# Three of the modulation's eight partial sums go from VectorE to ScalarE and GpSimd, and the gated unit and the folds change their places

## The chip, the cores and the metric

The kernel runs on one core of a Trainium2 chip. The metric is the device time of one launch in microseconds (us), taken as the median of several runs. The program is one straight list of instructions for each engine; the engines meet only at semaphores.

## The reference

Two transformer-like blocks are applied to one sequence of 256 tokens with 2048 features, all in float32. What matters here is the first block: its modulation, and the places where the modulation is used.

```python
mod = c_act @ w_ada[l] + b_ada[l]                       # one row of 2048 times 2048 x 12288
sh1, sc1, g1, sh2, sc2, g2 = [m[:, None, :] for m in jnp.split(mod, N_MOD, axis=-1)]
h = rms_norm(x, norm_mix_g[l]) * (1.0 + sc1) + sh1
proj = h @ w_in[l]
...
y = jax.nn.gelu(y).astype(u.dtype)                      # end of the state space branch
return y * jax.nn.sigmoid(y @ w_glu + b_glu)            # the gated unit
...
merged = (jax.nn.sigmoid(ga) * (y_ssm @ w_proj_ssm[l])
          + jax.nn.sigmoid(gb) * (y_att @ w_proj_attn[l]))
x = x + g1 * (merged @ w_out[l])
h2 = rms_norm(x, norm_mlp_g[l]) * (1.0 + sc2) + sh2
x = x + g2 * (jnp.square(jax.nn.relu(h2 @ w_ff1[l])) @ w_ff2[l])
```

## The kernel before

**Units.** Every weight matrix is cut into units of 128 partitions x 1024 float32 (512 KB): 984 of them, numbered by `n`, which is also called a tick. A product of float32 accuracy is made of three passes: the weight is split into a rounded part `whi` and the rest `wlo`. For each unit SyncE issues the load (L597), ScalarE writes `whi` (L2530), VectorE writes `wlo` as `raw - whi` (L2014), and TensorE does 24 products of 256 columns (L1036 to L1038), 12 of 512 columns (L1065 to L1067), or 16 of both kinds (L1049, L1053). Units of one output block form a panel. Around the change the panels are: `k` 0 (units 88 to 95), `v` 0 (96 to 103), `q` 1, `k` 1, `v` 1 (104 to 127), `glu` 0 and 1 (128 to 135), `ps` (136 to 151, the projection of the state space branch), `pa` (152 to 167), `w_out` (168 to 199), then the first `ff1`.

**Order.** Each engine walks over the ticks in the function `woven`: at each tick first `main(n)`, then the generators that have been started by `side(n)`, each up to its next `yield`. `main(n)` of ScalarE and VectorE prepares the units listed from after unit n+2 up to unit n+3 (`LOOK` is 3). There are four `whi`/`wlo` buffers, so ScalarE can't write the one of unit n+3 before TensorE is through with unit n-1.

**Raw buffers.** A loaded unit lies in one of four `raw` buffers, or, for units from 97 to 440, in one of two more in `F`: six in all. `place_of` gives each load the buffer that was given out longest ago. The load waits until what the buffer held has been read (`consumed`), and SyncE issues all loads in the order of the list.

**Modulation.** Two of its six parts are made at the start on TensorE. The other four are eight groups of 1024 columns, each of 16 loads of 512 KB (kind `acc` in the list of units). VectorE adds them up in `aacc`, one instruction for each load: `aacc = raw * cact[kt] + aacc` (L2003; L2000 for the first of a group). When a group is full, its sum over the partitions is taken: VectorE transposes 32x32 blocks and reduces (`folding`, L1426 and L1430, started at the group's closing tick), TensorE multiplies with `same` (L730), VectorE adds the bias (L1437). `ADAP` gives the pace: a list of pairs (unit, loads issued by then), with linear steps between. After a full group no `acc` load comes until the group's closing tick has passed (`resume`).

**Attention heads.** The eight heads of the first block are woven in at `HEAD_TICK`: TensorE makes scores, five ticks later transposes, two later the values; VectorE and ScalarE do the softmax between (L1502 to L1516 on VectorE). The second four heads start 2, 3, 4 and 11 ticks after the end of `v` 1.

**Gated unit.** When panel `glu` p is complete, ScalarE takes the tanh of four tiles (L2261), VectorE makes two halves of two instructions each (L1535 adds the two parts of `yg`, both in SBUF; L1537 multiplies), ScalarE rounds each half (L2268), and VectorE writes the rest (L1541), which is what TensorE waits for ahead of the units of `ps`: units 136 and 137 need p = 0, unit 138 on needs p = 1. For p = 0 these steps are set apart by `yield`s.

**GpSimd** has elementwise work of its own in the state space scan (L2771 to L2776, up to tick 90), then issues a few loads (`bias_loads`, `second_loads`), and has three multiplications at the end of the kernel (L2813).

## Time and profile before

| | us |
|---|---|
| median of 3 runs | 2991.28 (2989.44 to 2992.94) |
| the profiled execution | 2991.54 |
| span of its trace | 2990.2 |
| TensorE busy | 2930.2 (98%) |
| TensorE weight loads busy | 2496.6 |
| VectorE busy | 2011.6 (67%) |
| ScalarE busy | 1378.1 (46%) |
| GpSimd busy | 240.3 (8%) |

Times within the trace count from its first instruction. "Idle" of an engine is time in which it had no instruction running. Several VectorE instructions in a row overlap by some 0.1 us in the trace, so that the busy time of a stretch is a little less than the sum of its instructions.

### The profile page before, as it was taken

Reading aid. Unit: us, or ns where it says so; the run is one execution under the profiler, and the core shown is the slowest. Engines: PE = TensorE matmul, PEld = TensorE weight load, DVE = VectorE, ACT = ScalarE, POOL = GpSimd, SP = SyncE. Lnnn points to the kernel's source line nnn. Section 1 sums busy time; section 2 is a strip of 40 time slices with the busy share of each in tenths; the row PEclk is TensorE's granted clock in tenths of the full one; section 3 lists DMA queues with packets and bytes.
Section 4 is the critical chain, followed back from the end, with each engine's and each line's share of the span. In section 5 each row is a group of like instructions: output and inputs, shape, how many; then the busy total and the mean of one; then the engine's idle time right before and its main releaser. Section 6 shows DMA issues by size and latency. Waiting matters only on the chain.

```text
span 2990.2 us, 41690 instructions
## 1 busy us (share of the span) xinstructions
PE 2930.2 (98%) x16819; PEld 2496.6 (83%) x16819; DVE 2011.6 (67%) x2360; ACT 1378.1 (46%) x1688; POOL 240.3 (8%) x256
## 2 busy tenths in 40 slices
PE   6999999999999999999999999999999999999999
PEld 3788889788888888888989987778888888888887
DVE  5489878997767655556888776674546645555555
ACT  3343344444544434344566655554445444444443
POOL 6835510000000000000000000000000000000000
PEclk9999999999999999999999999999999999999999
DMA  9967688896787766665556565456555666666664
GB/s 351 330 213 211 208 292 298 301 320 206 230 264 253 238 190 188 197 184 176 173 169 194 179 190 155 155 159 194 188 191 169 191 187 188 194 190 190 189 192 163
DMA packets 303518, 631.64 MB, mean 211 GB/s; under 512 B 21872, under 2 KB 26384, under 8 KB 302752
## 3 DMA queue, kind: packets, MB, share of 16 engines
q1 hardware_dynamic: 298496, 618.74, 65.5%
q10 hardware_dynamic: 2800, 5.33, 0.5%
q0 software_dynamic: 2032, 4.90, 0.5%
q8 instruction: 136, 2.23, 0.3%
q14 instruction: 54, 0.44, 0.0%
HBM read 624.68 MB, written 4.21 MB: 210 GB/s over the span
## 4 chain that ended last, share of the span: by engine, by line
PE 85%; DVE 8%; DMA 4%; issue 2%; ACT 2%; ACTq 0%; DVEq 0%
PE PS L1065 16%; PE PS L1067 16%; PE PS L1066 16%; PE PS L1049 15%; PE PS L1053 8%; PE PS L1036 3%; PE PS L1037 3%; PE PS L1038 3%; DVE wlo L2014 2%; DMA raw<-in_w_ada 1%; DVE aacc L2003 1%; ACT whi L2530 1%; DMA raw<-in_w_in 1%; PE PS L693 1%; PE PS L826 1%
## 5 line engine op out<-in xcount | busy, mean ns | idle before, releaser
L2014 DVE TENSOR_TENSOR wlo<-raw,whi 128x1024 fp32r<-128x1024 f32 x857 | 1069.5, 1253 | 741.1 <-ACT whi L2530 740.6
L2530 ACT ACTIVATE whi<-raw 128x1024 fp32r<-128x1024 f32 x857 | 903.9, 1059 | 1058.9 <-PE PS L1067 607.7
L1065 PE MATMUL PS<-whi,R 128*128 128x512 f32 x2256 | 891.6, 395 | 7.8 <-DVE R L1541 5.4
L1066 PE MATMUL PS<-whi,R 128*128 128x512 f32 x2256 | 880.4, 390 | 0.0
L1067 PE MATMUL PS<-wlo,R 128*128 128x512 f32 x2256 | 880.2, 390 | 0.0
L1049 PE MATMUL PS<-R,whi 128*128 128x512 f32 x2048 | 515.1, 394 | 6.0 <-DVE R L1651 5.3
L1065 PEld LDWEIGHTS PS<-whi,R 128*128 128x128 f32 x2256 | 424.2, 188 | 107.8 <-issue 8.0
L1067 PEld LDWEIGHTS PS<-wlo,R 128*128 128x128 f32 x2256 | 424.1, 188 | 89.8
L1066 PEld LDWEIGHTS PS<-whi,R 128*128 128x128 f32 x2256 | 424.5, 188 | 85.3 <-issue 0.7
L1049 PEld LDWEIGHTS PS<-R,whi 128*128 128x128 f32 x2048 | 370.2, 190 | 73.1 <-issue 6.7
L1036 PE MATMUL PS<-R,whi 128*128 128x256 f32 x1280 | 368.0, 287 | 6.3 <-DVE wlo L2014 5.1
L1037 PE MATMUL PS<-R,whi 128*128 128x256 f32 x1280 | 363.3, 284 | 0.0
L1038 PE MATMUL PS<-R,wlo 128*128 128x256 f32 x1280 | 363.3, 284 | 0.0
L1053 PEld LDWEIGHTS PS<-R,wlo 128*128 128x128 f32 x2048 | 280.3, 191 | 20.1
L1053 PE MATMUL PS<-R,wlo 128*128 128x256 f32 x2048 | 286.4, 283 | 0.0
L1036 PEld LDWEIGHTS PS<-R,whi 128*128 128x128 f32 x1280 | 246.3, 192 | 14.1 <-DVE wlo L2014 8.4
L1037 PEld LDWEIGHTS PS<-R,whi 128*128 128x128 f32 x1280 | 246.4, 192 | 0.2
L1038 PEld LDWEIGHTS PS<-R,wlo 128*128 128x128 f32 x1280 | 246.3, 192 | 0.0
L2014 DVE TENSOR_TENSOR wlo<-F,whi 128x1024 fp32r<-128x1024 f32 x127 | 157.3, 1241 | 109.0 <-ACT whi L2530 108.8
L2530 ACT ACTIVATE whi<-F 128x1024 fp32r<-128x1024 f32 x127 | 134.6, 1060 | 176.2 <-PE PS L1067 60.4
L2805 POOL DMA_DIRECT2D F<-in_norm_mlp_post x1 | 0.5, 533 | 1635.7 <-ACT F L2483 1635.7
L2003 DVE SCALAR_TENSOR_TENSOR aacc<-raw,der,aacc 128x1024 f32<-128x1024 f32 x91 | 123.9, 1361 | 0.9 <-DMA raw<-in_w_ada 0.2
(432 smaller groups left out, 1757.6 us busy)
## 6 DMA issues: line engine op xcount, KB each, us to landing
raw<-in_w_in SPq DMA_DIRECT2D x275, 512.0 KB, 4.3
raw<-in_w_ff SPq DMA_DIRECT2D x175, 512.0 KB, 4.4
raw<-in_w_ada SPq DMA_DIRECT2D x136, 512.0 KB, 5.2
raw<-in_w_mlp_up SPq DMA_DIRECT2D x128, 512.0 KB, 3.8
raw<-in_w_mlp_down SPq DMA_DIRECT2D x128, 512.0 KB, 4.5
F<-in_w_ff SPq DMA_DIRECT2D x81, 512.0 KB, 4.4
F<-in_w_ada SPq DMA_DIRECT2D x56, 512.0 KB, 6.2
raw<-in_w_out SPq DMA_DIRECT2D x53, 512.0 KB, 4.6
```

The source lines that it names most:

```text
L693: t = pe.matmul(PS[o:o + 1, row_bank[q], g * T:g * T + T], cact[:, kt:kt + 1], words(j)[:, part * T:part * T + T], start=(n % 32 == 0), st ...
L1036: pe.matmul(o, whi[:, s, c:c + P], x.operand.hi(k), start=first, stop=False, skip_group_check=True)
L1037: pe.matmul(o, whi[:, s, c:c + P], x.operand.lo(k), start=False, stop=False, skip_group_check=True)
L1038: t = pe.matmul(o, wlo[:, s, c:c + P], x.operand.hi(k), start=False, stop=end, skip_group_check=True)
L1049: pe.matmul(PS[:, bank, :].rearrange("p (h n) -> p h n", h=2), whi[:, s, c:c + P], x.operand.both(k), start=(k == 0), stop=(k == 2 * x.uni ...
L1053: t = pe.matmul(PS[:, bank, 0:T], wlo[:, s, c:c + P], x.operand.hi(k), start=False, stop=(k == 2 * x.units - 1), skip_group_check=True)
L1065: pe.matmul(o, hi, whi[:, s, w], start=first, stop=False)
L1066: pe.matmul(o, lo, whi[:, s, w], start=False, stop=False)
L1067: t = pe.matmul(o, hi, wlo[:, s, w], start=False, stop=end)
L2003: v.scalar_tensor_tensor(a, r, cact[:, kt:kt + 1], a, ALU.mult, ALU.add).then_inc(acc_done, 1)
L2014: v.tensor_tensor(wlo[:, i % SPN, :], words(j), whi[:, i % SPN, :].bitcast(F32), ALU.subtract).then_inc(lo_done, 1)
L2530: a.activation(whi[:, i % SPN, :], words(j), ACT.Copy).then_inc(hi_done, 1)
```

## The change

1. Groups 1, 3 and 5 of the eight (`ACC_ON`) become loads of kind `pacc`: ScalarE multiplies the loaded words in place by `cact[kt]`, GpSimd adds them to `aacc2`, an accumulator of its own in `F`. VectorE keeps five groups.
2. Each kind has its own pace: `ADAP` for VectorE's groups, `ADAP_POOL` for the others. `resume` now holds back only after the first group.
3. A fold (transpose and reduce) runs at the tick of its group's last load (three ticks later for GpSimd's groups), ahead of the closing tick; the rest of the closing stays there.
4. The `yield` between the two halves of the gated unit 0 on VectorE is taken away.
5. The heads 5, 6 and 7 start 7, 11 and 14 ticks after the end of `v` 1 and no longer 3, 4 and 11.
6. GpSimd's second loads of `x` are issued at ticks 138, 146, 156 and 166 and no longer all queued at the end of `v` 1.
7. Some semaphores are merged.

```diff
-ADAP = ((20, 0), (78, 16), (84, 21), (101, 29), (185, 96), (207, 96), (300, 128))
+ADAP = ((20, 0), (78, 16), (84, 17), (174, 48), (207, 48), (300, 80))
+ADAP_POOL = ((92, 0), (116, 16), (150, 32), (182, 48))
+ACC_ON = ("v", "g", "v", "g", "v", "g", "v", "v")
...
+    aacc2 = fv(X2 + 2048, 1024)
...
-        late = int(np.interp(n, xs_, ys_)) - 128 + len(extra)
-        for e in range(min(1 if late < 4 else 2, late) if n >= resume else 0):
-            units.append(extra.pop(0))
-            if len(extra) % 16 == 0:
-                closes.append(close_at(n - LOOK + 1 + LAG))
-                resume = closes[-1][0] + LOOK + 1
-                break
-    assert not extra
+        for on, left in extra.items():
+            points, total = schedule[on]
+            late = int(np.interp(n, *zip(*points))) - total + len(left)
+            for e in range(min(1 if late < 4 else 2, late) if n >= resume or on == "g" else 0):
+                units.append(left.pop(0))
+                if len(left) % 16 == 0:
+                    if on == "v" and not resume:
+                        resume = close_at(n - LOOK + 1 + LAG)[0] + LOOK + 1
+                    break
...
+    fold_at = [acc_tick[u] + (0 if u[0] == "acc" else 3) for u in last_of]
+    fold_tick = {t: g for g, t in enumerate(fold_at) if g}
+    closes = [close_at(t + LAG) for t in fold_at]
...
-    HEAD_TICK = [end_of["v", i] + t for i in range(2) for t in (2, 3, 4, 11)]
+    HEAD_TICK = [end_of["v", i] + t for i in range(2) for t in ((2, 3, 4, 11), (2, 7, 11, 14))[i]]
...
             for half in range(2):
-                if half and p == 0:
-                    yield
                 f = full[:, half * 512:half * 512 + 512]
...
+                elif units[j][0] == "pacc":
+                    i = units[j][1]
+                    a.wait_ge(*landed(j))
+                    a.activation(words(j), words(j), ACT.Copy, scale=cact[:, i % 16:i % 16 + 1]).then_inc(pacc_scaled, 1)
...
-        def second_loads():
+        def second_load(p, heads, n):
 
             g.wait_ge(x_saved, 16)
-            for p, heads, n in ((0, 4, 138), (2, 4, 146), (1, 8, 156), (3, 8, 166)):
-                g.wait_ge(ya_ready, heads)
-                g.wait_ge(unit_done, n)
-                g.dma_start(fv(XR + 1024 * p, 1024), scr_x[:, 1024 * p:1024 * p + 1024]).then_inc(x2_in[p], 16)
+            g.wait_ge(ya_ready, heads)
+            g.wait_ge(unit_done, n)
+            g.dma_start(fv(XR + 1024 * p, 1024), scr_x[:, 1024 * p:1024 * p + 1024]).then_inc(x2_in[p], 16)
...
+        def partial_sum(idx, j):
+            i, kt = idx // 16, idx % 16
+            g.wait_ge(pacc_scaled, idx + 1)
+            if kt == 0:
+                g.wait_ge(y_done, 16)
+                if i:
+                    g.wait_ge(*freed_by("g", i))
+                g.tensor_copy(aacc2, words(j)).then_inc(pacc_done, 1)
+            else:
+                g.wait_ge(pacc_done, idx)
+                g.tensor_tensor(aacc2, aacc2, words(j), ALU.add).then_inc(pacc_done, 1)
```

## Rows read from the trace of the kernel before

**Rows 1.** The page: busy us, share of the span, instructions of each engine

```profile
PE 2930.2 (98%) x16819; PEld 2496.6 (83%) x16819; DVE 2011.6 (67%) x2360; ACT 1378.1 (46%) x1688; POOL 240.3 (8%) x256
```

**Rows 2.** Who TensorE waited for, whole span: total us, times, longest us

```profile
PE PS L1065 <- DVE R L1541: 5.4, 1, 5.4
PE PS L1049 <- DVE R L1651: 5.3, 1, 5.3
PE PS L1036 <- DVE wlo L2014: 5.1, 7, 1.1
```

**Rows 3.** Windows: length, busy us (x instructions) of each engine, clock, DMA share, GB/s

```profile
170.00:390.00 220.00, 217.56 (x1491) 181.82 (x1491) 202.68 (x269) 82.23 (x94) 113.58 (x66) 1.00 0.68 203
390.00:503.70 113.70, 113.38 (x768) 102.40 (x767) 86.44 (x105) 53.53 (x76) 5.34 (x10) 1.00 0.90 311
503.70:585.60 81.90, 76.54 (x433) 67.00 (x432) 74.96 (x101) 37.40 (x61) 1.07 (x2) 0.96 0.82 279
585.60:683.00 97.40, 94.96 (x612) 85.63 (x612) 90.53 (x84) 37.22 (x37) 3.17 (x6) 1.00 0.93 329
```

**Rows 4.** Timeline of VectorE and ScalarE around the gated unit

```profile
523.11 0.68 DVE L1535 TENSOR_TENSOR F<-R 128x512 f32<-128x512 f32 x1
...
528.47 0.68 DVE L1535 TENSOR_TENSOR F<-R 128x512 f32<-128x512 f32 x1
...
533.50 1.22 DVE L1541 SCALAR_TENSOR_TENSOR R<-PS,R 128x1024 fp32r<-128x1024 f32 x1
...
516.72 1.54 ACT L2261 ACTIVATE PS<-PS,der 128x256 f32<-128x256 f32 x4 [0.27 <-PE PS L1038]
```

**Rows 5.** Windows around TensorE's stop: engines as in rows 3, TensorE first

```profile
530.00:532.00 2.00, 0.00 (x0) 0.00 (x0) 1.07 (x1) 2.00 (x6) 0.00 (x0) 1.00 0.65 239
...
534.00:536.00 2.00, 1.13 (x3) 0.97 (x4) 1.96 (x5) 1.46 (x5) 0.00 (x0) 0.50 0.62 195
...
538.00:540.00 2.00, 2.00 (x8) 1.65 (x7) 1.90 (x4) 0.60 (x1) 0.00 (x0) 0.73 0.85 261
```

**Rows 6.** Windows with a shorter stop: engines as in rows 3

```profile
2250.00:2300.00 50.00, 46.72 (x272) 40.68 (x271) 32.25 (x53) 26.57 (x40) 0.53 (x1) 1.00 0.57 174
```

**Rows 7.** Windows of L2003 alone: VectorE busy us (x), clock, DMA share, GB/s

```profile
390.00:503.70 113.70, 29.41 (x23) 1.00 0.90 311
503.70:585.60 81.90, 23.50 (x19) 0.96 0.82 279
585.60:683.00 97.40, 32.89 (x27) 1.00 0.93 329
```

**Rows 8.** Timeline of VectorE, then of GpSimd, in the state space scan

```profile
207.85 1.22 DVE L2014 TENSOR_TENSOR wlo<-raw,whi 128x1024 fp32r<-128x1024 f32 x1
208.99 2.33 DVE L2003 SCALAR_TENSOR_TENSOR aacc<-raw,der,aacc 128x1024 f32<-128x1024 f32 x1
...
207.91 2.33 POOL L2773 TENSOR_TENSOR F<-F 128x512 f32<-128x512 f32 x1
```

**Rows 9.** Single lines of GpSimd and VectorE: duration ns min/median/max, first and last start

```profile
L2773 POOL TENSOR_TENSOR F<-F x16: 1276/2260/2330, 180.4 to 381.4; 128x512 f32<-128x512 f32 x16
...
L2813 POOL TENSOR_TENSOR F<-F x3: 2397/2397/2399, 2920.4 to 2963.9; 128x1024 f32<-128x1024 f32 x3
...
L2014 DVE TENSOR_TENSOR wlo<-raw,whi x130: 1215/1226/1227, 758.9 to 1291.9; 128x1024 fp32r<-128x1024 f32 x130
```

**Rows 10.** Groups by line: count | busy us, mean ns of one | idle before

```profile
L2014 DVE TENSOR_TENSOR wlo<-raw,whi 128x1024 fp32r<-128x1024 f32 x857 | 1069.5, 1253 | 741.1 <-ACT whi L2530 740.6
L2003 DVE SCALAR_TENSOR_TENSOR aacc<-raw,der,aacc 128x1024 f32<-128x1024 f32 x91 | 123.9, 1361 | 0.9 <-DMA raw<-in_w_ada 0.2
L2530 ACT ACTIVATE whi<-raw 128x1024 fp32r<-128x1024 f32 x857 | 903.9, 1059 | 1058.9 <-PE PS L1067 607.7 <-PE PS L1053 223.6 <-DMA raw<-in_w_in 86.6
```

**Rows 11.** Who waited for whom from 585 to 684

```profile
ACT whi L2530 <- DMA raw<-in_w_out: 23.1, 9, 4.2
```

**Rows 12.** DMA issues from 562 to 707: count, KB, median us to landing

```profile
raw<-in_w_ada SPq DMA_DIRECT2D x22, 512.0 KB, 5.9
```

More of the change, by code:

```diff
@@ L490, in program @@
     NSTART = len(units)
-    extra = [("acc", 16 * n + kt, 1, ada_src(g, q, kt)) for n, (g, q) in enumerate(acc_groups) for kt in range(16)]
+    ordinal = [ACC_ON[:n].count(on) for n, on in enumerate(ACC_ON)]
+    extra = {on: [(kind, 16 * ordinal[n] + kt, 1, ada_src(*acc_groups[n], kt)) for n in range(8) if ACC_ON[n] == on for kt in range(16)]
+             for on, kind in (("v", "acc"), ("g", "pacc"))}
+    schedule = {"v": (ADAP, len(extra["v"])), "g": (ADAP_POOL, len(extra["g"]))}
     def close_at(n):
@@ L501, in close_at @@
             n += 1
-    xs_, ys_ = zip(*ADAP)
-    resume, closes = 0, []
+    resume = 0
     for n in range(NEARLY, NW):
         units.append(weight_unit(n))
-        late = int(np.interp(n, xs_, ys_)) - 128 + len(extra)
-        for e in range(min(1 if late < 4 else 2, late) if n >= resume else 0):
-            units.append(extra.pop(0))
-            if len(extra) % 16 == 0:
-                closes.append(close_at(n - LOOK + 1 + LAG))
-                resume = closes[-1][0] + LOOK + 1
-                break
-    assert not extra
+        for on, left in extra.items():
[7 more added lines that the diff above has]
+                    break
+    assert not any(extra.values())
     at_unit = {u[1]: j for j, u in enumerate(units) if u[0] == "w"}
@@ L530, in prepared @@
         return range(first, at_unit[min(n + LOOK, NW - 1)] + 1)
-    acc_tick = {units[j][1]: n for n in TICKS for j in prepared(n) if units[j][0] == "acc"}
-    close_tick = [n for n, bank in closes]
-    assert all(acc_tick[16 * g + 15] < close_tick[g] for g in range(8))
-    close_bank = [bank for n, bank in closes]
+    acc_tick = {units[j][:2]: n for n in TICKS for j in prepared(n) if units[j][0] in ("acc", "pacc")}
+    last_of = [("acc" if on == "v" else "pacc", 16 * ordinal[n] + 15) for n, on in enumerate(ACC_ON)]
+    fold_at = [acc_tick[u] + (0 if u[0] == "acc" else 3) for u in last_of]
+    fold_tick = {t: g for g, t in enumerate(fold_at) if g}
+    closes = [close_at(t + LAG) for t in fold_at]
+    close_tick, close_bank = [n for n, bank in closes], [bank for n, bank in closes]
+    assert len(fold_tick) == 7 and all(fold_at[g] < close_tick[g] for g in range(8))
+    assert all(close_tick[g] + 2 < fold_at[g + 1] for g in range(7))
     row_bank, row_close_bank = (0, 7), (2, 5)
@@ L580, in consumed, with summed, freed_by @@
         kind, n = units[j][0], units[j][1]
-        return {"w": lo_done, "acc": acc_done, "row": row_done}[kind], n + 1
+        return {"w": lo_done, "acc": acc_done, "pacc": pacc_done, "row": row_done}[kind], n + 1
+    def summed(g):
+        return {"acc": acc_done, "pacc": pacc_done}[last_of[g][0]], last_of[g][1] + 1
     def landed(j):
         return raw_in[slot(j)], 16 * (nth[j] + 1)
+    def freed_by(on, i):
+        return acc_folded, [g for g in range(8) if ACC_ON[g] == on][i - 1]
     def modacc_at(g, q):
@@ L1420, in folding @@
         def folding(g):
-            o = acc_groups[g][0] * 16 + acc_groups[g][1] * 8
-            bank = close_bank[g]
             v.wait_ge(y_done, 16)
-            v.wait_ge(acc_done, 16 * g + 16)
-            v.transpose(turned32, aacc[:, :]).then_inc(v_own, 1)
+            v.wait_ge(*summed(g))
+            v.transpose(turned32, aacc[:, :] if ACC_ON[g] == "v" else aacc2).then_inc(v_own, 1)
             v.wait_ge(v_own, vt.one())
@@ L2032, in side @@
                 if n == t:
-                    new.append(folding(g) if g else modulation(g))
+                    new.append(folded_added(g) if g else modulation(g))
+            if n in fold_tick:
+                folding(fold_tick[n])
             if n in ROW_CLOSE:
@@ L2814, in scaled_o @@
             yield
+        def partial_sum(idx, j):
[9 more added lines that the diff above has]
+                g.tensor_tensor(aacc2, aacc2, words(j), ALU.add).then_inc(pacc_done, 1)
         def main(n):
-            return
+            for j in prepared(n):
+                if units[j][0] == "pacc":
+                    partial_sum(units[j][1], j)
         def side(n):
@@ L2827, in side @@
                 bias_loads()
-            if n == end_of["v", 1]:
-                second_loads()
+            for p, heads, t in ((0, 4, 138), (2, 4, 146), (1, 8, 156), (3, 8, 166)):
+                if n == t:
+                    second_load(p, heads, t)
             if n == end_of["w_out", 3]:
```

28 lines of the change are left out of this document (16 added, 12 removed).

## Prediction

> **What bounds the kernel now.** I read the page first, for each engine's share of the span. TensorE is busy for 2930.2 of 2990.2 us, and VectorE for two thirds [rows 1]. So no offloading can pay by its own size; it pays only where it shortens a time in which TensorE stands still. The second view was therefore the list of TensorE's waits. It is short: 5.4 us once for the last step of the gated unit (L1541), 5.3 us once for the second norm (L1651), and 5.1 us in seven pieces for a `wlo` of L1036 [rows 2]. The third view, the windows, puts them into time. I found the window edges by counting products for each unit: unit 92 starts near 390, the gated unit's first panel (128) at 503.7, `pa` (152) at 585.6, unit 184 at 683. In these three windows TensorE was idle for 0.3, 5.4 and 2.4 us [rows 3]. VectorE was busy for 76%, 92% and 93% of them, far above its mean, and the DMA share is 0.82 to 0.93. So the middle of the first block is the one place where TensorE, VectorE and DMA are all nearly full, and the change touches nothing outside it except the order of some heads. The loads after unit 184 keep their old pace in the new list (48 of 80 instead of 96 of 128 issued at unit 185, the same slope after 207).
>
> **The stall at the gated unit.** TensorE finishes panel `glu` 0 at 516.7, where ScalarE's tanh starts. VectorE makes the first half at 523.11, the second only at 528.47, one tick later because of the `yield`, and L1541 only at 533.50 [rows 4]. TensorE is through with `glu` 1 at 529.2 (counted), has nothing to do until 534.7, and then runs at a granted clock of 0.50, which is the 1.2 GHz level, until about 539.4 [rows 5]. In 4.7 us at half clock it does 2.35 us of work. The stall thus costs 5.4 + 2.35 = 7.7 us. A window with 3.3 us of idle time in all keeps the clock at 1.00 [rows 6], so what is left of the stall should cost only its own length.
>
> **The change, part by part.**
>
> *Gated unit, less `yield`.* Both halves now come in tick 132 and L1541 in tick 133. From 523.1, the four half instructions take 4 x 0.7 = 2.8 us, then ScalarE rounds (0.6), VectorE does one `wlo` (1.2) and L1541 (1.2). That gives 528 to 529 even if VectorE isn't earlier than before, against TensorE's need at 529.2, or about 528 because one head's products have moved out of this stretch. VectorE will be earlier: ticks 128 to 133 had seven `acc` instructions and have two, and the heads' softmax moves out of them. I take this stall as gone. If GpSimd holds up the two L1535, each by a whole addition of 2.4 us, 2.8 us of it stay.
>
> What is late next is the same chain for p = 1, needed by unit 138. From TensorE's end of unit 135 it takes tanh 1.54, halves 2.8, rounding 0.6, L1541 1.2: 6.2 us with 0.1 for handing on [rows 4]. TensorE has two units and a head's values until then. A unit of 12 products takes 2.7 us (spacing of 0.227 us in the trace), so 5.4 + 0.9 = 6.3 us. Before, the half clock covered this. Now it is even: I take 0.5 us, between 0 and 2.4.
>
> *VectorE's relief.* The new list gives VectorE 12, 8 and 8 `acc` instructions in the three windows, where it did 23, 19 and 27 [rows 7]. Next to each other they take 1.2 us each (1.28 with an overlap of 0.08). Off come 13.2, 13.2 and 22.8 us, and 73.2, 61.8 and 67.7 us are left of 113.7, 81.9 and 97.4.
>
> *GpSimd's additions.* 22, 11 and 15 of the 48 lie in the three windows. The nearest row is L2813, also a two-input operation of 1024 columns: 2.397 us, the same in all three instances [rows 9]. 48 x 2.4 = 115 us on an engine that is idle there. GpSimd is no bound by itself: one addition comes about every two ticks, 5.4 us.
>
> *What they do to VectorE.* In the scan both engines work at once. At 207.91 L2773 starts while L2014 runs and takes 2.33 us, though it can take 1.28. L2003 starts at 208.99 behind it and takes 2.33 us, and ends 1.1 us after L2773's end [rows 8, 9]. Each waits for the whole of the other. Over the kernel L2014 is 27 ns longer than alone (1253 against 1226) on 857 instances, and L2003 82 ns longer (1361 against 29.41/23 = 1279) on 91 [rows 7, 9, 10]: 23.1 + 7.5 = 30.6 us. GpSimd's scan holds 32 x 1.28 and 32 x about 0.64 us (half the columns) = 61.4 us. So VectorE loses at most 0.5 us for each us that GpSimd works, a bit less as the tables before the scan have a part in it. I take 0.45; the ends are 0 and 1. With it VectorE loses 23.8, 11.9 and 16.2 us in the three windows, about what it gained (51.9 against 49.2). VectorE's sums are 97, 73.7 and 83.9 us against 113.7, 74.2 (81.9 less 7.7) and 97.4. The middle window is full. VectorE enters it some 5 us ahead of TensorE (the `wlo` of unit 128 was ready 5.7 us early), so I put only 0.7 us of new waits there (0 to 4).
>
> The Trainium skill (SBUF — State Buffer, section Who interferes with whom) says the same and more sharply: a VectorE instruction with two SBUF inputs and a GpSimd instruction that reads SBUF exclude each other for the whole instruction, and the second fully blocks. By that rule the tanh and PSUM steps (L1537, L1541) are free of it, only L1535, L2014 and L2003 pay, and the row above agrees. It speaks against this change; its extreme is the first rival below.
>
> *ScalarE's scaling.* 48 x 1.06 = 51 us [rows 10] in 293 us, where ScalarE is busy for 128 [rows 3]. It has room. But it goes in order: a scaling waits behind the hand-over of the `whi` before it.
>
> *Buffers and DMA.* A `pacc` load holds its raw buffer longer than an `acc`: scaling 1.06, addition 2.4 and waiting about 1.0 (L2773's growth), against 1.2, so 3.3 us more. The DMA has to bring 70 loads in the first window (36 units, 12, 22), 43 in the second and 55 in the third, where it was 59, 43 and 59. The old third window shows what this does: ScalarE waited for loads in most units [rows 11], a load took 5.9 us to land [rows 12], DMA share 0.93, and TensorE lost 2.4 us, 2.5%. The first window goes to 70 loads in 113.7 us, 323 GB/s, the same rate; at 2.5% it would lose 2.8 us where it lost 0.3. With the spare lead of 5 us there I take 1.5 (between -0.3 and 4). In the third window there are four loads fewer, but each buffer is held longer: six buffers give 97.4 x 6 / 55 = 10.6 us per load instead of 9.9, and 15/55 x 3.3 + 0.3 for blocked `wlo` = 1.2 us of that go. It comes out 0.5 us short in 10.6. As the lead absorbs most of it, I take 0.5 us worse than now, between -2.4 (all idle time gone) and 4.6.
>
> *Folds, heads, second loads.* The fold's 2.4 us on VectorE are the same work a few ticks earlier, in a tick with no special need. If it is short, a `wlo` is late by 2.4 us, which the lead covers outside the middle window. For GpSimd's groups VectorE waits for GpSimd; three ticks (8 us) cover an addition of at most 3.5 us. The wait for `unit_done` in `second_load` has only GpSimd's additions of the next ticks behind it, and these need the same point in time through ScalarE anyway: 0. The last head ends at tick 150, before `pa` (152): 0.
>
> **Sum.** -7.7 + 0.5 + 0.7 + 1.5 + 0.5 = -4.5. The profiled execution is 2991.5 us, 0.3 above the median: 2987.0 us. The most that the change can take is all of TensorE's idle time in the windows with the half clock, 0.3 + 7.7 + 2.4 = 10.4 us: 2981. The stall of 5.3 us at L1651 stays, since its chain lies behind unit 199.
>
> **The rivals.**
>
> *VectorE becomes the bound through GpSimd (slower).* If nearly each addition holds up a VectorE instruction for its full length, VectorE's sum in the three windows is 202.7 + 115.2 f, f being the lost share. It exceeds the 293.0 us of the windows from f = 0.78 on. At f = 0.9 it is 306.4, or 13 us more: 3004. At f = 1 3015. For it: from 585 on VectorE has little work that reads PSUM between its `wlo`, and a long hold is more likely to meet the next one. Against it: f was at most 0.5 at a higher VectorE load (92%). With late buffers as a help to it, f = 0.7 would already do. Chance 0.15, with 0.05 for a milder slow case near 2999 from buffers alone (4.0 + 4.6 in the windows, and the chain for p = 1 with 2.4, in full, and some of the old stall left).
>
> *Everything works (clearly faster).* The lead covers the blocking and the loads, as TensorE's idle time of 0.3 us in the first window shows it can. Then -7.7 stays, and up to 2 us of the third window's idle time go: 2981 to 2984. Chance 0.25.
>
> *The stall moves but doesn't shrink.* The chain for p = 0 is done in time, but the loads behind it are not: SyncE issues in order, and the buffers held through the chain come free only when it ends. TensorE would lose some 5 us at units 139 to 145, without the half clock if in pieces: -7.7 + 5 + 2.7 for the rest = 0: 2989 to 2993. Chance 0.15. That the change does not do what it says (VectorE still doing all eight groups) is excluded by the diff.
>
> **How the numbers follow.** The forecast, 2984 to 2989.5, gets 0.40. A measurement can tell about 0.2% here, 6 us, so the bounds are 2985.3 and 2997.3. The lower third of the forecast's case (0.13) and the clear gain (0.25) are faster: 0.38. The rest of the forecast (0.27) and the moved stall (0.15) are same: 0.42. Slower: 0.20. Leaving out 0.1 at either side the range goes from 2981.5 to 3003.
>
> **What would show it.** In the new trace: no wait of TensorE for L1541 above 2.8 us, and clock 1.00 between 500 and 560; L2014 in 400 to 700 at a mean of about 1.5 us with maxima near 3.6 (1.22 + 2.4); `aacc2` additions between 2.4 and 3.6 us; ScalarE waiting for loads already from 400 on. The sum is wrong if TensorE's waits for `wlo` between 390 and 683 exceed 6 us, or if the DMA share falls in the windows while ScalarE waits.

## The result, and the profile after

The changed kernel takes 3003.74 us (median of 5 runs, 3001.39 to 3005.75), the kernel before 2991.28 (2989.44 to 2993.27). The ratio is 1.0040, with a 95% interval of 1.0030 to 1.0051: **12.5 us slower, or 0.4%**. The forecast was 2987.0, and its range ended at 3003.0.

The page after, busy time of each engine. It answers to [rows 1]: GpSimd has 119 us more, ScalarE 53 us more, but VectorE, which gave three groups away, is as busy as before.

```profile
PE 2934.0 (98%) x16819; PEld 2498.8 (83%) x16819; DVE 2013.4 (67%) x2312; ACT 1431.4 (48%) x1736; POOL 359.5 (12%) x304
```

The windows after between the same units as in [rows 3] (92, 128, 152 and 184), again with PE, PEld, DVE, ACT, POOL, then clock, DMA share and GB/s:

```profile
388.80:507.90 119.10, 115.58 (x769) 103.60 (x768) 95.31 (x88) 73.48 (x93) 59.68 (x31) 0.99 0.89 312
507.90:588.50 80.60, 75.93 (x431) 66.72 (x431) 72.55 (x84) 48.78 (x73) 28.74 (x13) 0.96 0.85 294
588.50:697.40 108.90, 99.01 (x614) 87.84 (x613) 92.28 (x73) 57.05 (x54) 41.99 (x22) 0.97 0.84 287
```

The first column carries the result. The same work took 113.7, 81.9 and 97.4 us; it now takes 5.4 more, 1.3 less and 11.5 more (15.6 in all, with edges counted to some tenths; the profiled execution's span is 14.2 longer, 3004.4 us). TensorE is idle for 3.5, 4.7 and 9.9 us (length less busy time), 18.1 in all where it was 8.1, and the granted clock is below 1.00 in all three windows. Outside them the traces hardly differ: the stretch before unit 92 is 1.2 us shorter than before, the one behind unit 184 is 0.2 us shorter. VectorE fills 80%, 90% and 85% of its windows, so it is not full, and the DMA share fell in the third from 0.93 to 0.84.

TensorE's waits after, from 388 to 700: total us, times, longest. The `wlo` of L2034 are those of L2014 before, L1084 and L1055 are L1065 and L1036, and L1561 is L1541.

```profile
PE PS L1084 <- DVE wlo L2034: 8.0, 4, 3.5
PE PS L1084 <- DVE R L1561: 4.7, 1, 4.7
PE PS L1055 <- DVE wlo L2034: 2.7, 4, 1.4
```

Before, the stretch had 5.4 us for L1541 and some 2 us for `wlo`. The gated unit's wait for p = 0 is gone; the 4.7 us are a new wait for p = 1 that stands in its place. And 10.7 us for `wlo` came along. The first of these waits starts at 404.6 and lasts 3.1 us, the longest starts at 596.7 and lasts 3.5 us, and the others are pieces of 0.6 to 1.4 us from 634 on.

VectorE's groups after, from 400 to 700: count, busy us, mean ns of one. In [rows 10] `wlo` has a mean of 1253 ns over the kernel.

```profile
L2034 DVE TENSOR_TENSOR wlo<-raw,whi 128x1024 fp32r<-128x1024 f32 x59 | 108.5, 1849 | 26.1 <-ACT whi L2552 25.7
L2034 DVE TENSOR_TENSOR wlo<-F,whi 128x1024 fp32r<-128x1024 f32 x31 | 46.8, 1517 | 6.9 <-ACT whi L2552 6.9
L1596 DVE TENSOR_TENSOR F<-F 128x1024 f32<-128x1024 f32 x4 | 7.4, 1859 | 0.1
L1537 DVE TENSOR_SCALAR F<-F 128x256 f32<-128x256 f32 x8 | 6.4, 799 | 0.3
```

GpSimd's additions and ScalarE's scaling after, single lines: ns min/median/max, first and last start.

```profile
L2851 POOL TENSOR_TENSOR F<-F,raw x30: 2375/2415/3196, 399.9 to 686.0; 128x1024 f32<-128x1024 f32 x30
L2556 ACT ACTIVATE raw<-raw,der x33: 1132/1151/1164, 388.0 to 684.8; 128x1024 f32<-128x1024 f32 x33
```

The instructions cost what was forecast (2.4 us, and 1.15 where 1.06 was taken). What they do to the others is the question.

SyncE's waits after, from 380 to 700: which reader of a raw buffer it waited for before it could issue the next load.

```profile
SPq L616 <- DVE wlo L2034: 101.9, 91, 4.2
SPq L616 <- POOL F L2851: 80.7, 35, 7.6
SPq L616 <- DVE aacc L2023: 42.0, 27, 4.8
SPq L616 <- POOL F L2848: 23.6, 3, 11.0
```

The last line is the copy that opens a group of GpSimd: three of them stopped all loads for 23.6 us, one for 11.0. The reason stands in two pieces of timeline. First GpSimd around the first copy, then SyncE's issues next to it:

```profile
393.40 0.59 POOL L2810 DMA_DIRECT2D F<-in_c_same  x1 [9.75 <-PE PS L811]
393.98 0.54 POOL L2811 DMA_DIRECT2D F<-in_c_flip  x1
394.50 4.24 POOL L2814 DMA_DIRECT2D F<-scr_b  x8
398.73 1.06 POOL L2848 COPY F<-raw 128x1024 f32<-128x1024 f32 x1
399.94 2.39 POOL L2851 TENSOR_TENSOR F<-F,raw 128x1024 f32<-128x1024 f32 x1 [0.15 <-POOL F L2848]
```

```profile
388.46 0.37 SPq L616 DMA_DIRECT2D raw<-in_w_in  x1
399.81 0.34 SPq L616 DMA_DIRECT2D raw<-in_w_ada  x1
```

The ten bias loads stand ahead of the copy on GpSimd's queue and wait until 393.4 for a point of TensorE (L811). The copy's buffer is the next to be given out, so no load of 512 KB is issued for 11 us. The third group starts late for another reason: its copy needs the fold of the group before.

```profile
594.67 1.03 POOL L2848 COPY F<-raw 128x1024 f32<-128x1024 f32 x1 [12.39 <-DVE F L1447]
```

TensorE's wait of 3.5 us starts 1.0 us behind the end of this copy.

Last, the gated unit p = 1 after, on VectorE. TensorE is through with `glu` 1 at 532.8.

```profile
532.83 2.59 DVE L2034 TENSOR_TENSOR wlo<-raw,whi 128x1024 fp32r<-128x1024 f32 x1 [0.39 <-ACT whi L2552]
535.35 1.27 DVE L2023 SCALAR_TENSOR_TENSOR aacc<-raw,der,aacc 128x1024 f32<-128x1024 f32 x1
536.54 1.21 DVE L2034 TENSOR_TENSOR wlo<-F,whi 128x1024 fp32r<-128x1024 f32 x1
537.68 0.41 DVE L1524 SCALAR_TENSOR_TENSOR F<-PS,F 128x256 f32<-128x256 f32 x1
538.73 0.67 DVE L1555 TENSOR_TENSOR F<-R 128x512 f32<-128x512 f32 x1
542.26 1.23 DVE L1561 SCALAR_TENSOR_TENSOR R<-PS,R 128x1024 fp32r<-128x1024 f32 x1 [0.66 <-ACT R L2290]
```

ScalarE's tanh ran only from 534.0 to 535.6, behind a scaling, two `whi` and a head's copy. VectorE then had two `wlo`, an `acc` and a head's step in front; the first `wlo` took 2.59 us where 1.22 is usual. From 532.8 to the end of L1561 the chain took 10.7 us.

### The profile page after: what moved, and what is told of

Read it like the earlier page. It is cut to its first block, busy times and chain, and to the rows that moved or that the text cites. A ratio compares the mean times of both kernels' runs of the same rounds, so it can differ in the third digit from the quotient of the medians.

```text
span 3004.4 us, 41739 instructions
## 1 busy us (share of the span) xinstructions
PE 2934.0 (98%) x16819; PEld 2498.8 (83%) x16819; DVE 2013.4 (67%) x2312; ACT 1431.4 (48%) x1736; POOL 359.5 (12%) x304
## 4 chain that ended last, share of the span: by engine, by line
PE 85%; DVE 7%; DMA 4%; issue 1%; ACT 1%; POOL 0%; SPq 0%; ACTq 0%; DVEq 0%; POOLq 0%
PE PS L1068 16%; PE PS L1084 16%; PE PS L1085 15%; PE PS L1086 15%; PE PS L1072 8%; PE PS L1055 4%; PE PS L1057 4%; PE PS L1056 4%; DVE wlo L2034 3%; DMA raw<-in_w_ada 2%; DMA raw<-in_w_in 1%; ACT whi L2552 1%; DMA raw<-in_w_proj_attn 1%; DVE aacc L2023 1%; PE PS L845 1%
## 5 line engine op out<-in xcount | busy, mean ns | idle before, releaser
L2034 DVE TENSOR_TENSOR wlo<-raw,whi 128x1024 fp32r<-128x1024 f32 x858 | 1106.3, 1295 | 758.1 <-ACT whi L2552 757.4
L1084 PE MATMUL PS<-whi,R 128*128 128x512 f32 x2256 | 893.5, 396 | 15.7 <-DVE wlo L2034 9.3
L1084 PEld LDWEIGHTS PS<-whi,R 128*128 128x128 f32 x2256 | 425.1, 188 | 117.0 <-issue 14.8
L1068 PEld LDWEIGHTS PS<-R,whi 128*128 128x128 f32 x2048 | 369.7, 189 | 72.6 <-issue 6.1
L1055 PE MATMUL PS<-R,whi 128*128 128x256 f32 x1280 | 367.4, 287 | 9.4 <-DVE wlo L2034 6.3
L1055 PEld LDWEIGHTS PS<-R,whi 128*128 128x128 f32 x1280 | 245.9, 192 | 17.3 <-DVE wlo L2034 9.5
L2034 DVE TENSOR_TENSOR wlo<-F,whi 128x1024 fp32r<-128x1024 f32 x126 | 165.3, 1315 | 98.7 <-ACT whi L2552 98.7
L2838 POOL TENSOR_TENSOR F<-F 128x1024 f32<-128x1024 f32 x3 | 7.2, 2401 | 694.8 <-ACT F L2536 694.8
```

The source lines that it names most:

```text
L1055: pe.matmul(o, whi[:, s, c:c + P], x.operand.hi(k), start=first, stop=False, skip_group_check=True)
L1068: pe.matmul(PS[:, bank, :].rearrange("p (h n) -> p h n", h=2), whi[:, s, c:c + P], x.operand.both(k), start=(k == 0), stop=(k == 2 * x.uni ...
L1084: pe.matmul(o, hi, whi[:, s, w], start=first, stop=False)
L2034: v.tensor_tensor(wlo[:, i % SPN, :], words(j), whi[:, i % SPN, :].bitcast(F32), ALU.subtract).then_inc(lo_done, 1)
```

## The experiments

Two theories compete. **Late starts** (theory A in the expectations): GpSimd opens its groups late, holds a raw buffer for up to 11 us, and the loads behind it are late. **The additions themselves** (theory B): they either hold the raw buffers longer (holding, theory D), or keep VectorE out of SBUF (shutting out, theory B1). Beside them, how much do the gated unit (theory C is that its stall only moves to p = 1), the heads and the folds give alone? All differences are to the kernel before, timed beside each run. Most intervals are some 3 us to either side, so a step between two runs is known to within some 4 us.

### Late starts

e1 lets GpSimd's first groups begin later, past the bias loads:

```diff
-ADAP_POOL = ((92, 0), (116, 16), (150, 32), (182, 48))
+ADAP_POOL = ((97, 0), (118, 16), (150, 32), (182, 48))
```

> The changed kernel with GpSimd's first group starting five units later (97 in place of 92, its 16 loads in 21 units), so that its first load lands when GpSimd has issued the bias loads. Theory A (the buffer of each GpSimd group's first load is held until GpSimd may copy it, and SyncE's queue stands behind it): SyncE's wait of 11.0 us for the first copy falls under 4 us, TensorE's wait of 3.1 us near 404 goes, and the time falls by 3 to 5 us, to about 2999.5. Theory B (VectorE loses the time to GpSimd's additions, wherever they start): the wait goes elsewhere, time within 1.5 us of the changed kernel's 3003.7.

Measured: 3011.79 us, 1.0062 (1.0047 to 1.0077), 19.1 slower than before and so worse than the change itself. TensorE's wait of 3.1 us near 404 did go, but SyncE's waits for copies fell only from 23.6 to 17.4 us, the longest now 7.4, and the 16 additions of the first group lie in 21 units instead of 24. TensorE waited 5.7 us for L1561, 5.7 for a head's L1538 and 9.2 for `wlo`. So the first start was mended and the kernel got slower. It may be that additions closer together cost more than the late start did; no run separates the two.

e2 lets GpSimd's folds run one tick after the last load instead of three, so that the next group's copy is free sooner:

```diff
-    fold_at = [acc_tick[u] + (0 if u[0] == "acc" else 3) for u in last_of]
+    fold_at = [acc_tick[u] + (0 if u[0] == "acc" else 1) for u in last_of]
```

> The changed kernel with the fold of GpSimd's groups one tick after the last load and not three. Theory A: GpSimd's wait for VectorE's fold (23.2 us in two, longest 12.4) falls by about 5 us each, SyncE's wait for the copies falls with it, TensorE's 3.5 us at the start of pa and the half clock behind it go: 4 to 7 us less, 2997 to 3000. Theory B: the sum of the work on VectorE and GpSimd is the same, so the time stays within 1.5 us of 3003.7.

Measured: 3002.95, 1.0030 (1.0017 to 1.0043), 10.3 slower than before: 2.2 better than the change, which is inside the noise. TensorE's wait of 3.5 us became one of 1.6 us. SyncE's waits for copies: 14.8 us, the longest still 11.0, which is the bias loads' one.

e15 moves those behind the copy, and e16 does so and takes the early fold as well:

```diff
-            if n == end_of["q", 0] + 2:
+            if n == end_of["q", 0] + 5:
                 bias_loads()
```

> The changed kernel with GpSimd's ten bias loads issued right behind the first copy (tick 92) and not ahead of it (tick 89). The first raw buffer comes free 5.4 us earlier, and nothing else moves. Theory A1 (the wait behind the bias loads costs what is lost at unit 96, 4 to 5 us with the half clock): SyncE's longest wait for a copy falls from 11.0 to about 5.6 us, TensorE's wait of 3.1 us goes: 2998 to 3000. If the lead hides it anyway and VectorE's blocking sets the pace behind it: 3001 to 3004.

> As the kernel with the bias loads behind the first copy, and the folds of GpSimd's groups one tick after the last load as well. All three late copies are then mended. If starts and exclusion add up, 1 to 3 us below the kernel with the bias loads moved alone: 2996 to 2999. Theory B keeps it at 2994 or above, since the 12.5 us of shutting out stay; below 2992 would refute it.

Measured: e15 3000.93, 1.0032 (1.0020 to 1.0043), +8.8; its longest wait for a copy is 7.2 us, and TensorE's wait of 3.1 us near 404 became one of 1.5. e16 2998.93, 1.0022 (1.0011 to 1.0033), +6.8; its waits for copies are 9.3 us, the longest 5.5. So the two late starts together are worth about 5.7 of the 12.5 us (the intervals of e16 and of the change just touch), and with them repaired the kernel is still clearly slower than before.

### Holding against shutting out

e4 keeps every copy and addition of GpSimd at its place with all its waits, but only on 64 of the 1024 columns (the rest of the sum is left out):

```diff
-                g.tensor_tensor(aacc2, aacc2, words(j), ALU.add).then_inc(pacc_done, 1)
+                g.tensor_tensor(aacc2[:, 0:64], aacc2[:, 0:64], words(j)[:, 0:64], ALU.add).then_inc(pacc_done, 1)
```

> The changed kernel with GpSimd copying and adding only the first 64 of the 1024 columns of each load (the rest of those three groups is left out of the modulation). All waits, loads and scalings stay. Theory A: the two late copies still wait for the bias loads and the folds, so at least two thirds of the loss against the time without any stall stay; 2998 to 3002. Theory B (exclusion between VectorE and GpSimd, and the length of an addition in the buffer's hold): L2034 falls to a mean of 1.23 us and the time falls to 2985 to 2992.

Measured: 2986.70, 0.9982 (0.9972 to 0.9992), 6.0 faster than before. This is the strongest evidence of all: the same order, scalings, pace and late starts (SyncE waits 20.4 us for copies, TensorE waits 3.0 us once, near 405), and 18.5 us less than the change. The cost lies in the additions' size. The waits of TensorE from 388 to 700 in this kernel:

```profile
PE PS L1084 <- DVE wlo L2034: 3.0, 1, 3.0
PE PS L1084 <- DVE R L1561: 0.7, 1, 0.7
```

Its windows between the same units as above:

```profile
389.20:506.00 116.80, 113.82 (x772) 102.81 (x771) 73.14 (x93) 74.08 (x95) 13.70 (x32) 1.00 0.92 331
506.00:581.30 75.30, 74.60 (x434) 65.70 (x433) 58.40 (x83) 48.51 (x73) 5.10 (x12) 1.00 0.86 312
581.30:675.50 94.20, 94.20 (x615) 85.72 (x614) 71.80 (x70) 54.71 (x52) 11.07 (x22) 1.00 0.92 322
```

Here VectorE is relieved indeed: 203.3 us in all, where the change has 260.1. The third window, which the change made 11.5 us longer, has no idle time of TensorE at all.

e8 adds to e4 only holding. Two fills of the other 960 columns (0.90 us each, no SBUF input) stand ahead of each thin addition, so the raw buffer is held about as long as in the change. As in e4, the sum over 960 columns is left out:

```diff
+                for e in range(FILLS):
...
+                    g.memset(aacc2[:, 64:1024], 0.0).then_inc(filled, 1)
```

> As the kernel with additions of 64 columns, but ahead of each addition GpSimd writes zeros over the other 960 columns of its accumulator, twice (no SBUF input). The raw buffer is held by GpSimd about as long as by a full addition (2 us or more), but nothing is read on GpSimd in that time. The 960 columns of the three groups are left out of the modulation. Theory D (long hold of the raw buffers makes the loads late): the time rises from 2986.7 to 2995 or more. Theory B1 (VectorE is shut out by GpSimd's two-input additions): L2034 keeps its 1.23 us and the time stays within 3 us of 2986.7.

Measured: 2990.97, 0.9997 (0.9988 to 1.0006), 1.3 faster than before and 4.7 above e4, which I put down to holding. SyncE waited 109.4 us for these additions, where it waited 80.7 in the change, so the buffers are held at least as long. That the fills leave VectorE's two-input work alone is seen in its group from 400 to 700; the second line is an exception, so a part of the 4.7 us may be this and not holding:

```profile
L2036 DVE TENSOR_TENSOR wlo<-raw,whi 128x1024 fp32r<-128x1024 f32 x63 | 77.1, 1227 | 60.2 <-ACT whi L2554 59.8
L1540 DVE TENSOR_SCALAR F<-F 128x128 f32<-128x128 f32 x8 | 5.1, 641 | 0.0
```

e9 adds to e4 shutting out, and holding hardly (SyncE waits 13.0 us for its additions). After the thin addition has given the raw buffer back, GpSimd takes x - x on 960 columns of its own accumulator, with two SBUF inputs. e11 does this twice on 640 columns. In both, the sum over the other 960 columns is left out.

```diff
+                if kt < 15:
...
+                    g.tensor_tensor(rest, rest, rest, ALU.subtract).then_inc(filled, 1)
```

> As the kernel with additions of 64 columns, but behind each addition, when the raw buffer is already given back, GpSimd does one two-input operation on 960 columns of its own accumulator (2.2 us, x - x). So VectorE is shut out as in the changed kernel, and the buffers are free as in the thin one, except where a long operation delays the next addition. The 960 columns of the three groups are left out. Theory B1 (shutting out): L2034's mean in the stretch rises to about 1.7 us and the time to 2998 to 3004. Theory D (buffers): the time stays at 2987 to 2990.

> As the kernel that shuts VectorE out behind the thin additions, but with two operations of 640 columns (about 1.2 us each, 2.4 together, the length of a full addition) in place of one of 960 (1.78 us). The other columns of the three groups are left out of the modulation. Theory B1 (the time goes with the time that VectorE is shut out): with one it was 5.5 us above the thin kernel for 26 us longer L2034; with two shutting out rises to 35 to 50 us and the time to 7 to 11 us above 2986.7, 2994 to 2998. If VectorE slips in between the two and nothing more is lost: 2990 to 2993. In neither case the full 3003.7, which needs the buffers held as well.

Measured: e9 2992.16, 1.0002 (0.9993 to 1.0012), -0.1 against before and 5.9 above e4. e11 2999.24, 1.0027 (1.0016 to 1.0038), +7.3 and 13.3 above e4. VectorE's and GpSimd's groups, first of e9, then of e11:

```profile
L2036 DVE TENSOR_TENSOR wlo<-raw,whi 128x1024 fp32r<-128x1024 f32 x63 | 99.3, 1584 | 34.4 <-ACT whi L2554 34.0
L2859 POOL TENSOR_TENSOR F<-F 128x960 f32<-128x960 f32 x42 | 82.3, 1959 | 0.0
```

```profile
L2036 DVE TENSOR_TENSOR wlo<-raw,whi 128x1024 fp32r<-128x1024 f32 x59 | 92.8, 1576 | 29.8 <-ACT whi L2554 29.2
L2862 POOL TENSOR_TENSOR F<-F 128x640 f32<-128x640 f32 x84 | 138.7, 1651 | 3.3
```

82.3 us of such work cost 5.9, and 138.7 us cost 13.3. The change's additions are 117.7 us; on the line between, that is some 10.5 us (an estimate from the two runs). With 4.7 for holding it makes 15.2 of the 18.5 us between e4 and the change. The remaining 3.3 I can't assign: the two may be worse together than each alone, or it is noise. The late starts are in all of these kernels, so the 5.7 us that mending them brings in the change are a part of the 18.5 and do not come on top.

### The parts without GpSimd

e5 is the kernel before without the `yield`, e7 has the later heads too, and e10 moreover takes the `acc` loads out of the units around the gated unit:

```diff
             for half in range(2):
-                if half and p == 0:
-                    yield
```

```diff
-    HEAD_TICK = [end_of["v", i] + t for i in range(2) for t in (2, 3, 4, 11)]
+    HEAD_TICK = [end_of["v", i] + t for i in range(2) for t in ((2, 3, 4, 11), (2, 7, 11, 14))[i]]
```

```diff
-        for e in range(min(1 if late < 4 else 2, late) if n >= resume else 0):
+        for e in range(min(1 if late < 4 else 2, late) if n >= resume and not 134 <= n < 140 else 0):
```

(in e10 the heads are at 2, 9, 12 and 14).

> The kernel before, less the yield in the gated unit 0, heads as before. If the yield alone is what helped with the later heads (4.5 us less than before), this gives 2987 to 2989; if the heads' work crowds the second panel's chain on VectorE, TensorE's wait for p = 1 grows to 5 us or more with a half clock, and the time is 2990 to 2993.

> The kernel before with two parts of the change alone: no yield in the gated unit 0, and the later heads 5 to 7. All eight sums stay on VectorE. Theory C (the gated unit's stall only moves to the chain of its second panel): TensorE's wait for the ys of p = 0 goes, and one of 3 to 5 us for p = 1 takes its place, time within 3 us of 2991.3. The prediction's account (the second chain takes about as long as TensorE's two units): the wait is under 1.5 us and the time 2984 to 2987.

> The kernel before without the yield, heads 5 to 7 at 9, 12 and 14 ticks, and no acc load listed from unit 134 to 139, so that VectorE has no acc and no head in front of the second panel's chain. By theory C the 4.0 us wait of TensorE for p = 1 falls below 1 us and the time is 2984 to 2987; if the loads that are caught up later crowd the DMA there, TensorE waits for wlo between 560 and 690 by 3 us more and the time stays at 2988.

Measured: e5 2989.34, 0.9988 (0.9978 to 0.9998), -2.9. e7 2988.19, 0.9983 (0.9973 to 0.9992), -4.5. e10 2990.46, 0.9995 (0.9986 to 1.0005), -1.8. The waits of TensorE in e7 from 388 to 700:

```profile
PE PS L1065 <- DVE R L1539: 4.0, 1, 4.0
PE PS L1036 <- DVE wlo L2012: 2.2, 3, 1.1
```

The wait for p = 0 is gone, and one of 4.0 us for p = 1 stands in its place, with no work of GpSimd around it: the chain begins on VectorE at 533.7, behind two `acc`, two `wlo` and a head's step, while TensorE is through with `glu` 1 at 528.2. e10 has no wait for p = 1, but waits for `wlo` of 3.7 us and several shorter ones for heads and folds: what it saved was given back.

e12 is the changed kernel with all eight groups on VectorE at the old pace; the folds, heads, second loads and the gated unit stay as changed:

```diff
-ADAP = ((20, 0), (78, 16), (84, 17), (174, 48), (207, 48), (300, 80))
-ADAP_POOL = ((92, 0), (116, 16), (150, 32), (182, 48))
-ACC_ON = ("v", "g", "v", "g", "v", "g", "v", "v")
+ADAP = ((20, 0), (78, 16), (84, 21), (101, 29), (185, 96), (207, 96), (300, 128))
+ADAP_POOL = ((0, 0), (1, 0))
+ACC_ON = ("v", "v", "v", "v", "v", "v", "v", "v")
```

> The changed kernel with all eight groups on VectorE and the loads at the old pace: folds at the last load's tick, the gated unit's yield gone, later heads, second loads one by one, no pause behind each group; nothing on GpSimd or ScalarE. If the loss is the offload's alone: 2986 to 2990, like the kernel with two of these parts. If the moved folds or second loads cost something: 2992 or more.

Measured: **2986.40, 0.9982 (0.9972 to 0.9991), 5.6 faster than before and the lowest of all**; it computes everything. Its waits of TensorE from 388 to 700 and its windows between the same units:

```profile
PE PS L872 <- DVE F L1596: 2.7, 1, 2.7
PE PS L1084 <- DVE R L1561: 1.4, 1, 1.4
PE PS L1055 <- DVE wlo L2034: 1.3, 3, 0.5
```

```profile
389.40:502.80 113.40, 113.40 (x771) 102.77 (x770) 92.95 (x111) 53.40 (x76) 5.35 (x10) 1.00 0.93 316
502.80:579.10 76.30, 74.71 (x434) 65.55 (x433) 70.44 (x97) 36.65 (x61) 1.07 (x2) 1.00 0.87 301
579.10:677.10 98.00, 95.28 (x615) 86.91 (x614) 90.62 (x84) 38.89 (x38) 3.18 (x6) 0.98 0.92 326
```

VectorE does all eight groups here, and is busy for 254.0 us, less than the change's 260.1: the blocked time in the change is longer than the work that was taken away. As the windows are shorter, VectorE fills more of them (82%, 92% and 92%, against 80%, 90% and 85%), yet TensorE is idle for 4.3 us instead of 18.1. And where VectorE is truly relieved, in e4, the time is the same as here (2986.70 against 2986.40). Relief of VectorE in busy time was worth nothing. Moving the three groups to GpSimd, with the pace of loads that goes with it, thus cost 12.5 + 5.6 = 18.1 us.

### The pace of the loads

The change also issues the groups' loads at another pace. e13 and e17 keep all groups on VectorE (as e12) and change `ADAP` only: e13 brings them early, e17 at the changed kernel's total pace.

```diff
+ADAP = ((20, 0), (78, 16), (88, 20), (126, 56), (140, 62), (183, 96), (207, 96), (300, 128))
```

```diff
+ADAP = ((20, 0), (78, 16), (84, 17), (92, 20), (116, 44), (150, 72), (174, 92), (182, 96), (207, 96), (300, 128))
```

> As the all-VectorE kernel, but the loads come earlier: 8 per 8 units from 88 to 127, 3 to 5 from 128 to 143. VectorE has less in front of the gated unit's chains. By theory C TensorE's wait for p = 1 (4.0 us) falls to under 2 us: 2983 to 2987. If the DMA can't bring 16 loads in 8 units (26 us) the wait for wlo between 380 and 500 grows by over 3 us: 2988 to 2992.

> All eight groups on VectorE, but the loads come at the pace of the changed kernel (both kinds summed up: 20 by unit 92, 44 by 116, 72 by 150, 96 by 182). If the offload's cost is in the pace of the loads, this is slow as well, 2995 or more. If it is in GpSimd's part, this stays within 3 us of the all-VectorE kernel at the old pace, 2984 to 2990.

Measured: e13 2988.75, 0.9990 (0.9981 to 1.0000), -3.2; its wait for p = 1 is 0.4 us, but TensorE stops for 5.3 us before 408.8 for a `wlo`, with no work of GpSimd there. e17 2992.64, 1.0003 (0.9993 to 1.0013), +0.5, with this wait at its head:

```profile
PE PS L749 <- DVE R L1600: 8.3, 1, 8.3
PE PS L1084 <- DVE R L1561: 2.6, 1, 2.6
```

The changed kernel's pace costs 6.1 us against e12 when VectorE does the work; 8.3 us of waiting there is the closing of a group (L1600), which the changed kernel does not have. So this run doesn't carry over to the change one to one; it shows that the pace alone can be worth as much as the stall at the gated unit. Against the pace as the cause in the change stands e4, which has that pace and is as fast as e12.

e14 gives one group alone to GpSimd (the second), the others to VectorE:

```diff
+ADAP = ((20, 0), (78, 16), (84, 17), (96, 19), (134, 32), (185, 80), (207, 80), (300, 112))
+ADAP_POOL = ((92, 0), (124, 16))
+ACC_ON = ("v", "g", "v", "v", "v", "v", "v", "v")
```

> The changed kernel with only group 1 on GpSimd (16 loads in units 92 to 124, where TensorE's lead is largest), groups 3 and 5 on VectorE. Theory B (cost per addition, worst where VectorE is full): a third of the additions and none in the gated unit's stretch, so most of the 12 us loss goes: 2988 to 2993; about 3 us of it, the wait behind the bias loads, stays. If it goes with the group starts alone, one of three late copies stays and it is 2988 too, but with L2034 in 400 to 700 at 1.4 us or less.

Measured: 3005.44, 1.0047 (1.0032 to 1.0062), +13.5: one group costs as much as three, which neither theory had. Units 96 to 99 take 18.5 us (17.7 in the change, 13.3 before), where the first additions and the late copy are. But e13 takes some 21 us for them without GpSimd (e17 takes 13.8), so the order and pace of the loads alone can make this stretch slow. From unit 152 on, where GpSimd has nothing to do, the kernel is slow too, with 7 to 8 `acc` loads for 8 units. The run mixes a dense pace with the group and doesn't separate them. How the cost grows with the number of groups stays open.

## Why the prediction was wrong

**What bounds the kernel** was read rightly: TensorE's standing still decides, and it all happens in the three windows. By window, the sum had +1.5, -6.5 (-7.7 + 0.5 + 0.7) and +0.5 us; their lengths changed by +5.4, -1.3 and +11.5. So the largest miss, 11 us, is the third window, then the middle one with 5 and the first with 4.

**The gated unit, p = 0 (-7.7): right** in its mechanism. Of the kernels without the `yield` only two still wait for p = 0: e5 for 0.7 us and e1 for 1.1.

**p = 1 (+0.5, up to 2.4): mis-sized.** It measured 4.7 us in the change, 4.0 in e7, 1.4 in e12 and 0.7 in e4. The step that failed is the chain of 6.2 us "from TensorE's end of unit 135". It was the sum of the steps as if both engines were free at that moment. With what stood in front on ScalarE and VectorE it took 10.7 us in the change. In e4, with GpSimd's work thinned, the chain takes 6.7 us and 0.7 us of waiting is left: in the changed order the additions make most of it. In e7 the chain takes 10.2 us without any addition of GpSimd; there two `acc` stand in front, where e12 has one. That these make its wait is read from the timeline and not tested.

**The clock.** "What is left of the stall should cost only its own length" was wrong as well. All three long stops of the change brought the 1.2 GHz level. Windows after of the stop of 3.1 us that ends at 407.7, and of the one of 4.7 us at the gated unit; columns as in the windows above:

```profile
404.00:408.00 4.00, 0.94 (x4) 0.48 (x3) 2.51 (x2) 2.48 (x3) 0.00 (x0) 1.00 1.00 377
408.00:412.00 4.00, 4.00 (x12) 3.10 (x12) 2.65 (x2) 3.88 (x5) 3.17 (x2) 0.58 1.07 404
```

```profile
544.00:550.00 6.00, 6.00 (x20) 4.79 (x20) 5.72 (x5) 4.28 (x9) 4.30 (x2) 0.67 0.46 127
```

The mean of 0.58 means that the engine was at the 1.2 GHz level for most of these 4 us. Behind the stop of 3.5 us the granted clock is 0.50 from 600 to 604. The length of a stop alone doesn't decide: the 3.3 us of idle time in [rows 6] are mostly one stop of 2.6 us that left the clock at 1.00, e12's stop of 2.7 us is followed by 0.60 over 4.3 us, and behind e4's stop of 3.0 us, which ends at 407.95, the clock stays at 1.00:

```profile
408.00:412.00 4.00, 4.00 (x16) 2.99 (x17) 1.57 (x2) 3.82 (x5) 0.64 (x2) 1.00 1.03 408
```

So a stop of about 3 us can cost the half clock or not, and the prediction's one row was too little to rule it out. From the clocks of the three windows (0.99, 0.96, 0.97), some 7.7 us of work time went to it, against 3.3 before (0.96 of 81.9). This is an estimate and a little high in both, since the clock was low for a part of the stops too; the column has two decimals, so each of these can be off by half a microsecond.

**The share that VectorE loses (0.45 taken): near.** The two-input and the `TENSOR_SCALAR` groups above are longer than unhindered by 45.3 us (`wlo`: 155.3 less 90 x 1.222), 4.0 (`acc`), 2.5 (L1596) and 6.5 us (L1537 and its neighbour): 58.3 us against 45 x 2.37 + 3 x 1.06 = 110 us of GpSimd, a share of 0.53. VectorE's busy time is 95.3, 72.6 and 92.3 us where 97, 73.7 and 83.9 were worked out. The 8.4 us in the third window are only in part blocking: against e4 the full additions bring 22.2, 14.2 and 20.5 us, where 23.8, 11.9 and 16.2 were taken. The Trainium skill (SBUF — State Buffer, Who interferes with whom) says which kinds of instruction meet: a VectorE instruction with two SBUF inputs contends with a GpSimd one that reads SBUF, not with one that only writes, and `tensor_scalar` can take the shared ports as well. The traces agree: in e8 write-only fills left `wlo` at 1227 ns, while `TENSOR_SCALAR` of 128 columns went from 289 ns (e4) to 641.

**The criterion failed.** This is the step that turned the sign: "it exceeds the 293.0 us of the windows from f = 0.78 on", and before it "about what it gained". A block of 1 to 2.4 us does not fill a window evenly. It falls into the chain from `whi` to `wlo` to TensorE, or into the gated unit's chain, and TensorE waits although VectorE is idle for 10 to 20% of the window. e12 shows the reverse: VectorE fills a larger share of each window, in small unblocked pieces, and TensorE waits less. e9 and e11 show the price of blocking with little holding: 5.9 and 13.3 us, at `wlo` means of 1584 and 1576 ns. I had put 0.7 us for it in the middle window and counted the first and third as covered by the lead. In the third, TensorE was idle for 9.9 us where it had been for 2.4, in one wait of 3.5 us and many short ones; in e4 it was not idle there at all.

**Buffers (+1.5 and +0.5): both too low, and a cause was missing.** I counted 3.3 us more for each held buffer; e8 puts all holding at 4.7 us of time, against the 2.0 us of these two terms. Not counted were GpSimd's late starts: the bias loads ahead of the first copy (11.0 us without a load) and the fold ahead of the third (12.4 us of waiting). The prediction considered moved instructions on GpSimd's queue only for the second loads. They are worth about 5.7 us in the change (e16) and less when VectorE isn't blocked: e4 has them all, and TensorE's only wait above 0.7 us there is one of 3.0 us.

**Folds, heads and second loads (0): right.** e12, which has them all, is 2.7 us below e5, which has none; the two intervals overlap, so a gain is possible but not shown.

**The rivals.** The slower rival named the right place and the right mechanism, but let it decide only from a lost share of 0.7 or 0.78. It decided at 0.53. Its time, 3004, is what came, but by luck: it was worked out for a share of 0.9, by the same criterion that failed (which for f = 1 gives 3016 and not 3015). The moved stall did not come: its place was units 139 to 145, and between the wait at the gated unit, which ends at 543.6, and 596 TensorE has no wait above 0.4 us. What moved is the stall to p = 1, which the forecast itself had as a term of 0.5 us. That my forecast of 2987.0 is near the time of the kernel without GpSimd's part (e12, 2986.4) is a coincidence too, since the sum held 2.7 us for what GpSimd does.

**What would show it.** Against the list: a wait for L1561 above 2.8 us came (4.7); the clock fell near 544 (0.64 from 540 to 544); `wlo` had means of 1.85 and 1.52 us, 1.73 together where about 1.5 was written, with a maximum of 3.46 as written; `wlo` waits of TensorE of 10.7 us passed the mark of 6; ScalarE waited for loads already before 500 (18.0 us for those of `w_in` in `F`, 3.8 before); and the DMA share fell in the third window, from 0.93 to 0.84. The two signs named for a wrong sum both came.

## What to carry to other kernels

Sum of busy time against the length of a window says whether an engine can be full; it doesn't say whether an operation handed to its neighbour will hurt. Where GpSimd and VectorE both take two SBUF inputs, cost each GpSimd instruction as a stop of VectorE of up to its own length (a `wlo` of 1.22 us took up to 3.46 here), at a moment when the critical chain needs it, and shrink or avoid it before offloading. Before a step goes to another in-order queue, list what stands in front of its first instruction, and ask which buffers that first instruction holds.

## What the runs showed of the hardware that I had not expected

- The share that VectorE lost was 0.53 of GpSimd's time, but the loss of time of the kernel was some 15% of it (18.1 of 118 us), so most of the blocking still fell into slack.
- A single stop of TensorE of 3.1 us was followed by a granted clock of 0.58 over 4 us, and one of 2.7 us (e12) by 0.60; one of 3.0 us (e4) and one of 2.6 us (before) left it at 1.00.
- A fill that only writes (0.90 us for 960 columns) leaves a two-input `wlo` at 1227 ns, but more than doubles a `TENSOR_SCALAR` of 128 x 128 (289 to 641 ns).
- x - x with one buffer as both inputs takes 1.78 us for 960 columns unhindered; an addition of two buffers takes 2.40 us for 1024.
- ScalarE's scaling in place takes 1.15 us, where the plain copy of the same size takes 1.06.
